# Weight sums moved into the norm, and the value transposes put behind the first inversion level

## The edit

The four weight sums of the first such slab of each feed-forward phase go from the places ahead of the residual to the norm of that phase, between the sum of squares and the reciprocal. In the mixer the first level goes ahead of the value transposes on TensorE; ScalarE copies its result, and issues the block loads of pair 0, before the value's SiLU; VectorE scales the value rows after the copies of the second level. Two waits of TensorE at the start (`xn`, `gcum`) move to the first user.

```diff
 # TensorE, start of the mixer
-        pe.wait_ge(pre.sem["xn"], 4)
...
                     if k == 0:
                         pe.wait_ge(pre.sem["xT"], 4)
+                        pe.wait_ge(pre.sem["xn"], 4)
 # TensorE, v_tokens(h)
+            if h == 0:
+                pe.wait_ge(pre.sem["gcum"], 1)
...
         square_sums(0)
-        pe.wait_ge(pre.sem["gcum"], 1)
 # TensorE, levels(p)
-            if p < PAIRS - 1:
-                v_tokens(hb)
             pe.wait_ge(s_yl, 128 * (p + 1))
...
             i.then_inc(pr.next("XY32_ps"), 1)
+            if p < PAIRS - 1:
+                v_tokens(hb)
             gotp("XY32_a", p)
 # ScalarE, values(h)
             tap(h, "v", vT[:, :], 1, 2, 2 * T)
+            if h >= 2:
+                mod_rows(h)
+            if h >= 3 and h % 2:
+                first_level(h // 2 - 1)
             got("vconv", h)
             nc.scalar.activation(vT[:, :], vT[:, :], ACT.Silu).then_inc(hd.next("vsilu"), 1)
 # ScalarE, head(h, between)
             if h >= 2:
                 values(h)
-            if h:
+            elif h:
                 mod_rows(h)
 # ScalarE: the head of pair(p) becomes a function
+        def first_level(p):
+
             if p in (0, PAIRS - 1):
                 act.wait_ge(s_inw, 32 * (p + 1))
...
                 blocks_loaded(nc.scalar, p, 0)
             gotp("G32_ps", p)
             nc.scalar.activation(G32, ps[0][:, 0:256].rearrange("p (u c) -> p u c", u=8), ACT.Copy, scale=-1.0).then_inc(pr.next("G32"), 1)
+
+        def pair(p):
+
+            hb, par = last_head(p), p % 2
+            if p == PAIRS - 1:
+                first_level(p)
             gotp("XY32_ps", p)
 # VectorE, pair(p)
-            if p < PAIRS - 1:
-                v_rows(hb)
-                mod_kept(hb)
             gotp("XY32_ps", p)
...
             nc.vector.tensor_copy(X[32:64, 0:8, 0:32], ps[1][32:64, 0:256].rearrange("p (u c) -> p u c", u=8)).then_inc(pr.next("XY32_d"), 1)
+            if p < PAIRS - 1:
+                v_rows(hb)
+                mod_kept(hb)
             gotp("G64_ps", p)
 # VectorE, norm(n) of the dense layers
+                if n != 1:
+                    wsums(l, n // 2, 1, True)
+                    wsums(l, n // 2, 1, False)
                 dve.wait_ge(ly.sem["nroot"], ly.value(l, "nroot", n + 1))
                 link(nc.vector.reciprocal(rnb[:, 0:T], rnb[:, 0:T]))
 # VectorE, ffn(n), ahead of its residual
-                if n == 1 and l < LAYERS - 1:
-                    wsums(l + 1, 0, 1, True)
-                    wsums(l + 1, 0, 1, False)
 # VectorE, before layer 0, ahead of the experts' outputs
             if l == 0:
-                wsums(0, 0, 1, True)
-                wsums(0, 0, 1, False)
                 for k in range(KC):
                     env.weighted(k)
                     if k >= 1:
                         first_gained(k - 1)
 # VectorE, ahead of the residual after w_o
-            wsums(l, 1, 1, True)
-            wsums(l, 1, 1, False)
```

More of the change, by code:

```diff
@@ L779, in decays @@
             nc.scalar.activation(decT[:], decT[:], ACT.Exp).then_inc(hd.next("decT"), 1)
-        def pair(p):
-            hb, par = last_head(p), p % 2
+        def first_level(p):
             if p in (0, PAIRS - 1):
```

## The computation

```python
def first_block(...):                     # 256 tokens, 1024 channels
    u  = modulate(rmsnorm(h,  norm_mix_g), sh_m, sc_m)
    uc = modulate(rmsnorm(hc, norm_mix_g), mod_c[0], mod_c[1])
    y, _ = gated_deltanet(u, uc, ...)     # 8 heads, 2 directions, chunks of 64:
                                          # each chunk solves a unit lower triangular system
    h = h + gt_m * y
    h = h + gt_f * ec_moe(...)            # 16 experts, 32 tokens each: silu(x Wg) * (x Wu), then Wd
    return rmsnorm(h, final_g)

def second_block(x, ...):                 # 2 layers
    for l in range(2):
        x = x + 0.5 * swiglu_ffn(rms_norm(x, g_ffn1[l]), w_up1[l], w_down1[l])
        ...                               # linear recurrence and attention, gated
        x = x + m @ w_o[l]
        x = x + 0.5 * swiglu_ffn(rms_norm(x, g_ffn2[l]), w_up2[l], w_down2[l])
```

## Baseline

| what | before |
|---|---|
| median of 3 runs | 2922.11 us |
| profiled execution, its own time | 2922.5 us |
| its span | 2920.7 us |
| TensorE busy | 2475.4 us (85%) |
| VectorE busy | 835.7 us (29%) |
| ScalarE busy | 486.9 us (17%) |
| chain that ended last | PE 66%, DMA 29%, DVE 2%, ACT 2% |

### Profiler output for the unedited kernel

One profiled execution on the slowest core, in us unless ns is written; L12 is line 12 of the kernel. 1 busy time (PEld: TensorE's weight loads), 2 busy tenths in 40 slices (PEclk: granted clock), 3 DMA queues, 4 the chain that ended last, 5 costly groups with the idle time before them and its releaser, 6 DMA issues.

```text
span 2920.7 us, 38794 instructions
## 1 busy us (share of the span) xinstructions
PE 2475.4 (85%) x17167; PEld 1821.2 (62%) x17167; DVE 835.7 (29%) x1680; ACT 486.9 (17%) x1049; POOL 151.7 (5%) x274
## 2 busy tenths in 40 slices
PE   7989888556665665555999999999999999999999
PEld 4666674112211221111898867899999986788998
DVE  2555532000000000000650442245245224332540
ACT  3443321000000000000210125111011012530200
POOL 0364410000000000000000000000000000000000
PEclk9989889887877877877999999999999999999999
DMA  7534429999999999999534434344454353434430
GB/s 248 153 102 123 131 98 414 426 426 427 427 428 427 428 427 428 427 428 415 202 137 151 139 124 151 138 148 163 138 194 149 133 173 102 173 116 149 169 138 36
DMA packets 209300, 686.74 MB, mean 235 GB/s; under 512 B 36684, under 2 KB 73965, under 8 KB 183533
## 3 DMA queue, kind: packets, MB, share of 16 engines
q1 hardware_dynamic: 204781, 683.74, 60.9%
q10 hardware_dynamic: 4352, 0.53, 0.1%
HBM read 680.04 MB, written 4.19 MB: 234 GB/s over the span
## 4 chain that ended last, share of the span: by engine, by line
PE 66%; DMA 29%; DVE 2%; ACT 2%; SPq 1%; issue 1%; ACTq 0%; DVEq 0%
PE bank L1770 17%; DMA slab_ring_more<-in_moe_w_down 10%; PE bank L1805 10%; DMA slab_ring_more<-in_moe_w_gate 9%; PE bank L1906 8%; DMA slab_ring_more<-in_moe_w_up 6%; PE bank L381 5%; PE bank L1752 4%; PE bank L1737 3%; PE bank L1829 3%; PE bank L1364 2%; PE bank L1849 2%; DMA slab_ring<-in_w_up 2%; PE bank L410 1%; PE bank L1969 1%; DMA slab_ring<-in_moe_w_up 1%
## 5 line engine op out<-in xcount | busy, mean ns | idle before, releaser
L1364 PE MATMUL bank<-slab_ring,chosen_xT 128*32 128x512 f32 x1248 | 200.9, 780 | 124.6 <-DMA slab_ring<-in_moe_w_up 64.3
L1805 PE MATMUL bank<-ffn_hidden,slab_ring 128*128 128x256 f32 x1408 | 304.6, 379 | 0.0
L1805 PEld LDWEIGHTS bank<-ffn_hidden,slab_ring 128*128 128x128 f32 x1408 | 267.2, 190 | 36.2
L1906 PE MATMUL bank<-layer_uT,slab_ring 128*128 128x256 f32 x1024 | 233.7, 382 | 0.0
L1364 PE MATMUL bank<-slab_ring_more,chosen_xT 128*32 128x512 f32 x800 | 136.4, 818 | 94.4 <-DMA slab_ring_more<-in_moe_w_up 52.6
L1364 PEld LDWEIGHTS bank<-slab_ring,chosen_xT 128*32 128x32 f32 x1248 | 39.1, 128 | 277.9 <-DMA slab_ring<-in_moe_w_up 110.6
L1906 PEld LDWEIGHTS bank<-layer_uT,slab_ring 128*128 128x128 f32 x1024 | 189.9, 190 | 31.2 <-issue 7.7
L1521 DVE TENSOR_TENSOR beaten_then_hidden<-bank,beaten_then_hidden 128x512 f32<-128x512 f32 x16 | 11.1, 692 | 560.8 <-PE bank L1364 560.8
L1770 PE MATMUL bank<-layer_uT,slab_ring 128*128 128x128 f32 x1280 | 149.5, 275 | 0.0
L1364 PEld LDWEIGHTS bank<-slab_ring_more,chosen_xT 128*32 128x32 f32 x800 | 25.5, 130 | 196.7 <-DMA slab_ring_more<-in_moe_w_up 82.4
L381 PE MATMUL bank<-uT,slab_ring 128*128 128x512 f32 (+1 forms) x384 | 145.2, 536 | 2.0 <-DVE gate_total L1089 2.0
(11 more groups left out here) (416 smaller groups left out, 3494.2 us busy)
## 6 DMA issues: line engine op xcount, KB each, us to landing
slab_ring<-in_w_up SPq DMA_DIRECT2D x44, 2048.0 KB, 8.0
slab_ring<-in_moe_w_up SPq DMA_DIRECT2D x39, 2048.0 KB, 46.2
slab_ring<-in_moe_w_gate SPq DMA_DIRECT2D x39, 2048.0 KB, 45.4
slab_ring<-in_moe_w_down SPq DMA_DIRECT2D x38, 2048.0 KB, 46.1
slab_ring<-in_w_in SPq DMA_DIRECT2D x28, 2048.0 KB, 7.9
slab_ring_more<-in_moe_w_down SPq DMA_DIRECT2D x26, 2048.0 KB, 46.6
slab_ring_more<-in_moe_w_gate SPq DMA_DIRECT2D x25, 2048.0 KB, 45.4
slab_ring_more<-in_moe_w_up SPq DMA_DIRECT2D x25, 2048.0 KB, 45.9
```

The source lines that it names most:

```text
L1364: ins = nc.tensor.matmul(out[32 * c:32 * c + 32, 0:cols], x, slot_of((q * EXPERT_SLABS + i) % NRE).rearrange("p (k n) -> p k n", k=2 if co ...
L1805: i = nc.tensor.matmul(ps[4 + m // 2][:, (m % 2) * T:(m % 2 + 1) * T], w[:, (k - k0) * D + m * P:(k - k0) * D + (m + 1) * P], hid[:, k, :] ...
L1906: i = nc.tensor.matmul(ps[banks[j // 2]][:, (j % 2) * T:(j % 2 + 1) * T], w[:, k * 512 + j * P:k * 512 + (j + 1) * P], x[:, k, :], start=( ...
```

## On the chip

The edit saved 0.82% of the run time.

The changed kernel takes 2898.92 us as the middle of three executions (2895.37 to 2902.65); the kernel before, timed beside it, takes 2922.62 us (median). A fourth execution, at 8533.79 us, lies far outside and is left out of the comparison. The ratio is 0.9918 with a 95% interval of 0.9898 to 0.9937, or about 24 us less (18 to 30). The profiled execution took 2902.65 us; its span is 2900.3 us against 2920.7, 20.4 us less.

A forecast was written before the change was run, and what follows sets the result against it. Transfers were taken to set the pace from the mixer's end until the dense layers, then TensorE; 2922.1 - 10 (handover) - 6.5 (pairs) - 0.5 (waits) = 2905 us, range 2897 to 2913.

The forecast's parts named there:

- The handover from the experts to the dense layers: Where the experts end: with the sums in the norm, TensorE starts near 1382.3 in place of 1392.17; 10 us less.
- the first slab came early enough: At the experts' end: by estimate the first slab lands one transfer, some 5 us, ahead of the second.
- The experts were predicted to pass on what the mixer gains: Through the experts transfers set the pace, so an earlier mixer end moves the whole weight stream and the end forward.
- the three pairs: In the mixer: the first level fills the SiLU gap, the value transposes the copies' gap; 6.5 us less.
- two moved waits: At the mixer's start: the earlier start without these two waits of TensorE was put at 0.5 us.
- Pair 0: In the mixer: the wait of 5.65 us for blocks shrinks only as their transfers are issued sooner, about 2 us.
- Pair 1: In the mixer: by the order of the operations the 64 by 64 level begins about 2.5 us sooner.
- Pair 2: In the mixer: it may lose a little to pair 3's blocks; no size given.
- The late sums in the other three norms: In the other norms: the reciprocal is some 2 us late, but TensorE's first slab takes 8.80 us; cost 0.

## Afterwards

### Why the prediction held in its sum, and where its terms were off

The kernel takes about 24 us less (18 to 30), and the main cause is two hold-ups of TensorE that went, of about the same worth. First, at the end of the experts VectorE stood in its own order at a wait for the second slab of the dense layers, and then at four sums of it, before it would add the experts' output that TensorE's next matmul needed. With those sums moved alone the kernel took 2910.55 us, 10.7 us less, and TensorE's idle time there fell from 11.21 to 1.41 us. Second, in three pairs of heads TensorE stood at the value transposes for ScalarE's SiLU, and later at copies, while the first inversion level was free to run. With that order changed alone the kernel took 2909.36 us, 12.5 us less (7.3 to 16.1), of which 8.4 us are the shorter ways over the pairs in the trace. The other 4 us are not shown to be of the change: that run had a higher granted clock between the pairs, which the whole change does not show.

- **The handover from the experts to the dense layers was predicted at 10 us.** It measured 9.8 us in the trace of the whole change, and 10.7 us alone. That it falls in two halves was tested: with the sums left in place but reading the first slab, TensorE's idle time fell to 6.08 us and the kernel's time by 4.0 us. So the first slab came early enough, which the prediction had only estimated. The Trainium skill, "Trainium Architecture — The Big Picture", section "Inside one NeuronCore", says that each engine runs a program of its own and meets the others only through semaphores. The trace agrees: VectorE idled 6.20 us at the slab while the scatter that it could have added had ended at 1380.97 us.
- **The experts were predicted to pass on what the mixer gains, as transfers set the pace there.** This held: with the pairs' order changed alone, a lead of 14.6 us at the last pair was still 14.2 us where the dense layers begin. In the profiled run of the whole change 13.4 us at the first gather became 10.4 us at the last scatter. This loss does not come with the change: the gather's 32 matmuls took 5.57 us there against 4.04 us before, at a granted clock of 0.69 against 1.00; with only the sums at the experts' end moved, and the mixer untouched, they took 5.56 us too, and with only the pairs' order changed 4.04.
- **The mixer was predicted at 6.5 us for the three pairs and 0.5 us for two moved waits; this is the step that was mis-sized.** Both together, without the moved sums, measured 10.6 us. Pair 0 gave 0.9 us, not the 2 us by which its block loads were to come sooner: the last of them was issued 1.9 us sooner, but took 6.21 us to land in place of 5.23. Pair 1 gave 2.8 us for 2.5. Pair 2 gave 4.6 us where the prediction feared some loss to pair 3's blocks, which held nothing up. From the end of the modulation to the 64 by 64 level pair 2 had taken longer than pair 1 (11.2 against 7.5 us), at a granted clock of 0.60 against 0.82; after the change it takes 6.6 us at 0.91. Of the 4.6 us some 3.6 are idle time that went (0.8 of it in a gap for which the profile shows no wait) and 1.0 faster matmuls. The prediction priced idle time alone; in its sum the clock has no term.
- **Two waits of TensorE at the start, moved to their first user, were predicted at 0.5 us**, with little work behind them. In fact head 1's query projection stood behind the gate sums, which VectorE made only after the value convolution; with these waits alone moved, the way from the square sums to the modulation behind that projection shrank from 9.6 to 5.8 us. The whole kernel gained only 1.6 us, ratio 0.9994 (0.9984 to 1.0003), so for the end the 0.5 us is not refuted.
- **The late sums in the other three norms were predicted to cost 0.** This held: with those sums alone moved the time was 2922.05 us, ratio 1.0002 (0.9993 to 1.0012). The reciprocal began 1.7 us late, while TensorE was in a first slab of 8.80 us and found its scaled input ready after it.

The predicted 2905 us was 6.1 us too slow, and the measured 2898.92 us lies in the range from 2897 to 2913, near its fast end. Of the 6.1 us some 3.6 are the mixer's (10.6 us for 7.0) and 0.7 the handover's; the last 2 us or so lie within the intervals and have no cause shown.

### What to carry to other kernels

An engine's program order is a wait list: before each wait for a transfer, ask what stands behind it that is ready and that another engine needs, and put that first. Work with slack goes where its engine waits for others anyway, which an idle time ahead of a later row shows; three of the four moves here were from one such place to another and did nothing. A gap in front of a stream that sets the pace was worth its full length here, but price it by stage and at the clock that TensorE has there.

### What the runs showed of the hardware

TensorE's granted clock at the experts' start differs between runs whose work there is the same. Two rows of the timeline of TensorE, one of the kernel before and one of the kernel in which only the sums at the experts' end were moved, whose mixer and gather are those of before:

```profile
465.92 4.04 PE L1346 MATMUL bank<-one_hot,u_token_major 128*128 128x128 f32 x32 [1.85 <-DVE one_hot L1489]
```

```profile
465.06 5.56 PE L1346 MATMUL bank<-one_hot,u_token_major 128*128 128x128 f32 x32 [1.85 <-DVE one_hot L1489]
```

In both TensorE had idled 1.85 us; the granted clock over the 32 matmuls is 1.00 in the first and 0.69 in the second. They took 1.5 us more in the second, and with the 96 after the gather (12.20 us for 10.51) some 3.2 us were lost before the weight stream went on. The Trainium skill, "TensorE: Matmul & The Clock Gate", section "What's actually happening", names two levels of the clock and says that the count of slow matmuls differs between runs of one kernel; these rows agree. So gains of 2 to 3 us in a stage before the experts cannot be read from one trace.

In pair 2 there is a gap of TensorE amid the 32 by 32 matmuls of the second level, 2.46 us before and 1.67 us after, for which the profile shows no wait. It is in all eight traces, from 1.39 to 3.74 us. A DMA packet of the kind "instruction", of 16 KB, starts near it each time: within 0.1 us of the gap's start in four of the five traces with the old order, 1.1 us after it in the fifth, and 0.8 to 1.0 us ahead of it in the three with the new order. Whether TensorE waits for instructions there was not tried. And ScalarE's table load for SiLU, 1.28 us, was hidden under the convolution before; it now follows the first level's copy, and in pair 1 SiLU starts at 253.20 us, 0.4 us after the convolution's end. It holds nothing up there.
